# Three buffers each for the two halves of an expert weight chunk, requests paced by the cut, and the slot addresses computed later

## The diff under test

`HE` goes from 6 to 3. `lo` gets three buffers of its own instead of overwriting the raw chunk, and most weight requests wait for the cut of the slot's former chunk instead of TensorE's use of it. In the stage between mixer and experts, the rows of `x1d` are stored ahead of the slot scatters, VectorE computes the slot addresses behind the gain and shift, two cuts and the remainder of block 1's rows, one more cut goes ahead of block 0's hidden product, and the order of fill-in matmuls (`keep_running`), of one router product, of ScalarE's `z_T` and of a table load changes.

```diff
-RE, HE = 12, 6
+RE, HE = 12, 3
...
-        hi_e = [at("hi_e0", [P, CH], F32R, 136)] + hi_m + lo_m + [at("hi_e5", [P, CH], F32R, 168.5)]
-        lo_e = [at(f"lo_r{s}", [P, CH], F32R, RAW_KB[s]) for s in range(RE)]
+        hi_e = [at("hi_e2", [P, CH], F32R, 136)] + hi_m
+        lo_e = [at("lo_e2", [P, CH], F32R, 168.5)] + lo_m
...
-                sp.wait_ge(chunk_used, b * 12 + (q - RE + 1))
+                if isinstance(b, int) and SPLIT <= b * 12 + q - RE < GU:
+                    sp.wait_ge(chunk_used, b * 12 + q - RE + 1)
+                else:
+                    sp.wait_ge(lo_ready, cuts_to(b, q - RE))
                 fetch(q, src)
...
-            sp.wait_ge(chunk_used, nblk * 12 + (6 - RE + 1))
+            sp.wait_ge(lo_ready, cuts_to(nblk, 6 - RE))
...
             fetch_rows(P, gidx, x1n)
+            for t in range(NT):
+                pool.wait_ge(x1_ready, t + 1)
+                pool.dma_start(x1d_v[t], x1[:, t]).then_inc(x1_out, 16)
+            pool.wait_ge(x1_out, 16 * NT)
+
             pool.wait_ge(slots_clear, 16)
             pool.wait_ge(dest_ready, 1)
...
-            for t in range(NT):
-                pool.wait_ge(x1_ready, t + 1)
-                pool.dma_start(x1d_v[t], x1[:, t]).then_inc(x1_out, 16)
             pool.wait_ge(slots_out, 16 * 2 * NT)
             pool.dma_start(slots, slotd.rearrange("(s i) c -> s (i c)", s=P)).then_inc(slots_in, 16)
             pool.wait_ge(slots_in, 16)
-            pool.wait_ge(x1_out, 16 * NT)
...
             transpose_z(3)
+            router_logits(3)
...
-            keep_running(5)
-            router_logits(3)
-            keep_running(27)
+            keep_running(24)
...
-                    h_, l_ = hi_e[q % HE], lo_e[q % RE]
+                    h_, l_ = hi_e[q % HE], lo_e[q % HE]
...
-                    if q % HE < SPLIT and q >= SPLIT:
-                        act.wait_ge(chunk_used, q % HE + 1)
+                    if q >= GU:
+                        act.wait_ge(chunk_used, (q - GU + 2) % HE + 1)
...
+            z_T(NT - 1)
             deviation(NT - 1, lnv, 4 * NT, lsd)
-            z_T(NT - 1)
...
-            act.activation(warm, cst[:, 36:37], ACT.Silu)
...
-            body(1, 0, GU, GU + DN, skip=SPLIT, prev=False, prev2=False)
+            body(1, 0, GU, GU + DN, skip=HE, prev=False, prev2=False)
...
             order_experts()
-            slot_addresses()
...
             cut_e(0, GU + 1)
             fetched_lo()
+            slot_addresses()
+            cut_e(0, GU + 2)
             dve.wait_ge(silu_done, 1)
             dve.tensor_tensor(he, he, two_banks(2), ALU.mult).then_inc(he_ready, 1)
-            cut_e(0, GU + 2)
```

More of the change, by code:

```diff
@@ L887, in _ @@
                     mm.then_inc(wo_used, 1)
+            router_logits(1)
+            router_logits(2)
+            transpose_z(3)
+            router_logits(3)
             def keep_running(times):
@@ L892, in keep_running @@
                     pe.matmul(ps[:, 5], fold, hi_e[0][:, 0:512], start=True, stop=True)
-            router_logits(1)
-            router_logits(2)
-            transpose_z(3)
             pe.wait_ge(fold_set, 3)
             pe.wait_ge(hi_ready, NM + 1)
-            keep_running(5)
-            router_logits(3)
-            keep_running(27)
+            keep_running(24)
             pe.wait_ge(sel_ready, 1)
@@ L966, in first_block @@
                     if c < SPLIT:
-                        h_, l_ = hi_e[c % HE], lo_e[c % RE]
+                        h_, l_ = hi_e[c % HE], lo_e[c % HE]
                         pe.wait_ge(row_hi, c + 1)
@@ L1590, in cut_e @@
                 dve.wait_ge(hi_ready, cuts_to(b, q))
-                dve.tensor_tensor(lo_e[q % RE], raw_e[q % RE], hi_e[q % HE].bitcast(F32), ALU.subtract).then_inc(lo_ready, 1)
+                dve.tensor_tensor(lo_e[q % HE], raw_e[q % RE], hi_e[q % HE].bitcast(F32), ALU.subtract).then_inc(lo_ready, 1)
             cut_e(0, 0)
```

## What the kernel has to compute

```python
def grouped_moe(x2d, router_w, w_gu, w_dn):        # 512 tokens x 1024, 16 experts, top 2
    probs = jax.nn.softmax((x2d @ router_w).astype(jnp.float32), axis=-1)
    ...                                            # best group of 4, then the top 2 experts in it
    dest = jnp.zeros((n_slots,), jnp.int32).at[order].set((pad_start[sorted_e] + rank).astype(jnp.int32))
    ...
    def expert_block(args):
        xb, e = args
        a, b = jnp.split(xb @ w_gu[e], 2, axis=-1)
        return (jax.nn.silu(a) * b) @ w_dn[e]
    ...
    return jnp.einsum('nk,nkd->nd', gate_w.astype(x2d.dtype), y_slots)

def reference(...):
    ...
        x = layer_norm(ALPHA * x + h, ln_mix_g[l], ln_mix_b[l])
        m = grouped_moe(x.reshape(B * S, D), router_w, expert_w_gate_up[l], expert_w_down[l])
        x = layer_norm(ALPHA * x + m.reshape(B, S, D), ln_ffn_g[l], ln_ffn_b[l])
```

## Baseline

| what | value |
| --- | --- |
| time, median of 3 runs | 1007.76 us (1007.33 to 1011.07) |
| profiled execution: its time, its span | 1007.76 us, 1005.9 us |
| granted TensorE clock, mean | 0.968 |
| PE, DVE, ACT busy | 930.9, 819.9, 614.1 us (93%, 82%, 61%) |
| chain that ended last | PE 72%, DVE 18%, issue 4%, ACT 4%, DMA 2% |
| 600 to 700 us | PE 99.25, DVE 94.85, ACT 82.91 us of 100; DMA share 1.02, 415 GB/s |

### One profiled run, no edit

The page is one execution under the profiler, slowest core; times in us unless marked ns, Lnnn a source line. Parts: engine busy times, 40 slices in busy tenths (PEclk is TensorE's granted clock), DMA queues, the critical chain, the costliest instruction groups (busy, mean ns, idle before and its releaser), DMA issues.

```text
span 1005.9 us, 11981 instructions
## 1 busy us (share of the span) xinstructions
PE 930.9 (93%) x4409; PEld 751.5 (75%) x4409; DVE 819.9 (82%) x757; ACT 614.1 (61%) x572; POOL 220.2 (22%) x95
## 2 busy tenths in 40 slices
PE   8999999999999999999999999999999999998610
PEld 6788797778888788578788878887888887666410
DVE  3488849675876565899899989998998988999758
ACT  3323435353572334468887888788877777889521
POOL 1300000000000101321307030721250003376315
PEclk9999999999999999999999999999999999999765
DMA  9732212213134645789999999999999999999242
GB/s 295 216 108 84 84 42 84 84 48 107 63 135 175 255 164 203 262 315 416 416 409 417 417 416 411 418 417 414 411 418 400 393 391 405 419 417 391 83 167 84
DMA packets 71139, 273.00 MB, mean 271 GB/s; under 512 B 6826, under 2 KB 26430, under 8 KB 53168
## 3 DMA queue, kind: packets, MB, share of 16 engines
q1 hardware_dynamic: 63488, 252.79, 64.5%
q0 software_dynamic: 7600, 19.51, 5.6%
HBM read 264.56 MB, written 15.79 MB: 279 GB/s over the span
## 4 chain that ended last, share of the span: by engine, by line
PE 72%; DVE 18%; issue 4%; ACT 4%; DMA 2%; SPq 0%; DVEq 0%; ACTq 0%; POOLq 0%
PE ps L1005 22%; PE ps L1038 16%; PE ps L608 9%; PE ps L613 9%; PE ps L609 8%; DVE lo_r L1591 7%; PE ps L935 2%; DVE ot L1573 1%; ACT sc L1137 1%; PE ps L643 1%; PE ps L670 1%; ACT hi_e L1229 1%; DMA raw_m<-in_w_in 1%; ACT hi_m L1080 1%; PE ps L922 1%
## 5 line engine op out<-in xcount | busy, mean ns | idle before, releaser
L1591 DVE TENSOR_TENSOR lo_r<-raw_e,hi_e 128x2048 fp32r<-128x2048 f32 x66 | 148.0, 2279 | 3.5 <-ACT hi_e L1229 3.5
L1005 PE MATMUL ps<-lo_r,xeh 128*128 128x512 f32 x512 | 141.9, 399 | 6.3 <-DVE lo_r L1591 4.8
L1229 ACT ACTIVATE hi_e<-raw_e 128x2048 fp32r<-128x2048 f32 x66 | 123.2, 1912 | 2.3 <-DMA raw_e<-in_expert_w_down 2.1
L1005 PEld LDWEIGHTS ps<-lo_r,xeh 128*128 128x128 f32 x512 | 95.2, 190 | 35.7 <-DVE lo_r L1591 16.6
L1591 DVE TENSOR_TENSOR lo_r<-raw_e,hi_m 128x2048 fp32r<-128x2048 f32 x51 | 115.1, 2280 | 0.1
L608 PE MATMUL ps<-xh,hi_m 128*128 128x512 f32 x288 | 114.7, 398 | 0.0
L609 PE MATMUL ps<-xl,hi_m 128*128 128x512 f32 x288 | 112.5, 391 | 0.0
L527 POOL DMA_INDIRECT yd<-ye,slots x13 | 72.9, 5610 | 134.4 <-ACT ye L1289 98.0
L1376 DVE TENSOR_TENSOR lo_m<-raw_m,hi_m 128x2048 fp32r<-128x2048 f32 x27 | 61.8, 2290 | 49.3 <-ACT hi_m L1080 49.2
L1229 ACT ACTIVATE hi_m<-raw_e 128x2048 fp32r<-128x2048 f32 x51 | 95.7, 1910 | 4.1 <-PE ps L975 4.1
L1409 DVE SCALAR_TENSOR_TENSOR cacc<-hg,cwt,cacc 128x512 f32<-128x512 f32 x120 | 82.2, 744 | 0.0
(11 more groups left out here) (346 smaller groups left out, 1881.3 us busy)
## 6 DMA issues: line engine op xcount, KB each, us to landing
raw_e<-in_expert_w_gate_up SPq DMA_DIRECT2D x117, 1024.0 KB, 15.1
raw_e<-in_expert_w_down SPq DMA_DIRECT2D x36, 1024.0 KB, 15.8
raw_m<-in_expert_w_down SPq DMA_DIRECT2D x32, 1024.0 KB, 15.7
raw_m<-in_w_in SPq DMA_DIRECT2D x20, 1024.0 KB, 5.3
raw_m<-in_expert_w_gate_up SPq DMA_DIRECT2D x19, 1024.0 KB, 15.8
raw_m<-in_w_o SPq DMA_DIRECT2D x4, 1024.0 KB, 5.0
yt<-yd SPq DMA_DIRECT2D x4, 1024.0 KB, 8.2
gtab<-grow POOLq DMA_DIRECT2D x3, 768.0 KB, 8.7
```

Of the source, the lines that this page charges most:

```text
L1005: mm = pe.matmul(ps[:, k], rows_[:, c], cols[:, k * 512:(k + 1) * 512], start=(c == 0 and n == 0), stop=(c == GU - 1 and n == len(pairs) - 1))
L1229: act.activation(hi_e[q % HE], raw_e[q % RE], ACT.Copy).then_inc(hi_ready, 1)
L1591: dve.tensor_tensor(lo_e[q % RE], raw_e[q % RE], hi_e[q % HE].bitcast(F32), ALU.subtract).then_inc(lo_ready, 1)
```

## A guess before measuring

TensorE and VectorE, both nearly full in the expert blocks, were taken as the bound. 1007.8 + 1 (start) + 9 (gather wait) + 1 (clock) + 8 (blocks) = 1026.8 us, stated as 1025 for overlap, range 1012 to 1038.

## Measured

The edit cost 2.8% of the run time.

The changed kernel took 1037.65 us (median of 4 runs, 1036.56 to 1037.97), the kernel before beside it 1008.67 us: a ratio of 1.0283, 95% interval 1.026 to 1.0306. It is 29 us slower, 0.35 us inside the upper end of the range that was forecast.

A forecast was written before the change was run, and what follows sets the result against it.

The forecast's parts named there:

- allowance for overlap: Whole kernel: some of the summed delays overlap, so the sum of 1026.8 us was stated as 1025 us.
- The late gather: Start of the expert blocks: block 2's gather goes out at about 455.4 us, not 440.2; TensorE waits about 9 us.
- The start: Ahead of block 0's hidden product: some 2.5 us added, about 1.5 us saved by the earlier router product; 1 us in sum.
- The lower clock behind the pauses: Behind TensorE's pause at block 2's gather: 1 us added for a lower granted clock.
- The blocks: Expert blocks: late cuts stall 1.7 us in three places and lose about 1 us four times; together about 8 us.
- The other side: DMA engines, full 460 to 930 us: if the true limit, more lead brings about 1000 us; faster by over 0.5%: 0.07.

## Review

### Why the direction and both causes were right, and the sizes were not

**What caused the loss.** The kernel took 29.0 us longer (ratio 1.0283), from two separate causes. First, three instead of six buffers for the rounded half of the weight chunks: this edit alone cost 13.8 us (1020.85 against 1007.03 us). Second, the changed order of work between mixer and experts: this alone cost 16.3 us (1023.35 us), and putting only the slot addresses and scatters back into the changed kernel took the loss from 29.0 to 19.9 us. The forecast of 1025 us was 12.7 us short, and that its range held the result by 0.35 us was luck: three of its terms and its allowance for overlap were together some 13 us too small, and its wait at the gather was 2 us too large.

**The late gather: right in mechanism, 6.8 us against a forecast of 9.** The prediction read that VectorE's work moved ahead of the slot addresses filled 15 us, so that the gather of block 2 would go out at 455.4 us and TensorE would wait for it. It went out at 457.2 us, its rows were there at 466.5 us, and TensorE paused for 6.8 us. The wait was shorter since TensorE itself came to that transpose at about 459.8 us and not at 455. The path is long because three small transfers follow one another: 7.1 us from the last scatter's issue to its landing, 5.3 us for reading the table back, 9.2 us for the gather. The Trainium skill, "DMA: Bandwidth & Descriptors", section "Anatomy of one DMA", puts the fixed cost of a GpSimd transfer at about 2.0 us and says that the wait for the write's receipt dominates, above all where the target is HBM. The trace agrees for the four scatters of 1 KB issued from 437.0 to 441.1 us, which took 2.1 to 2.3 us while the DMA engines were nearly idle (share 0.03). The last two, at 442.4 and 443.6 us, took 5.6 and 7.1 us: a batch of weight requests began at 442.49 us, and the share was 0.88 from 444 to 446 us. For such transfers the measured figures decide.

**The start: mis-sized, 1 us forecast, 4.2 us measured by the profile.** The prediction set 2.5 us for VectorE's added work against 1.5 us saved by the earlier router product. The added work was sized well: from the ranks' matmul to block 0's hidden transposes the time grew from 41.4 to 44.1 us, by 2.7 us, about the cut moved ahead (2.28 us) and a wait of 0.58 us for ScalarE. The saving was not there: the ranks' matmul came 1.5 us later in the changed kernel's profile, and the router order alone measured no gain (1.0005, 0.9991 to 1.0018). The matmuls that had kept TensorE running ahead of the last router product were gone, TensorE stood still for 1.1 us, and the granted clock from 379 to 384 us was 0.50, the lower of its two levels (1.2 GHz), instead of 0.77. The 16 router products then took 3.6 us instead of 1.9, so that they began 1.5 us earlier and ended no earlier (383.2 against 383.0 us). VectorE had the selection ready only 0.2 us later than before, at 389.75 us; but TensorE was still at the 24 fill-in matmuls behind the router product, which took 8.3 us where 27 had taken 6.4, and this made the 1.5 us.

**The lower clock behind the pauses: mis-sized, 1 us forecast, about 3.4 us measured.** There were two pauses, and the prediction counted one. After 4.0 us without work at block 0's hidden transposes the granted clock was 0.57 from 436 to 440 us, and block 1's gate and up lost 1.5 us; after the 6.8 us pause it was 0.75 from 467 to 474 us, and the down product behind it lost 1.9 us. In the first stretch a 512-column matmul began every 415 ns, in a warm one every 227 ns. The Trainium skill, "TensorE: Matmul & The Clock Gate", section "Wait — 56ns, not 53.3ns?", gives 426.7 ns at 1.2 GHz and 215.7 ns at 2.4 GHz for this size; the trace agrees within some 5%.

**The blocks: right in mechanism, 8 us forecast, 13.8 us measured.** The forecast's own terms, three times 1.7 us and four times 1 us, make 9.1 us and not 8. The prediction said that with three buffers the cut of the third down chunk waits for the last gate chunk and stands ahead of the silu, so that VectorE's last down cut comes late for TensorE, 1.7 us at three passages from a small to a large block. The profile shows 1.9 us there. The term that was mis-sized is the other passage, from a large to a small block: 1.0 us forecast, 1.9 us measured, four times. There the cut of the small block's third chunk also waits, until TensorE has done the last down chunk. It stands ahead of the rounding of the hidden rows, so VectorE's remainder of these rows begins 4.5 us behind their transposes instead of 2.2, and the cuts behind it come late. Seven passages at 1.9 us are 13.3 us. With four buffers, one more, the loss was gone (1007.80 against 1007.03 us): the cut then waits for one chunk earlier and is done when the silu is due.

**Nothing overlapped.** The prediction took 1.8 us off its sum because parts might hide one another. No such gain shows: the two causes measured alone give 30.1 us and together 29.0 us, a difference within the intervals, and the seven passages cost 13.2 us in the timeline of the changed kernel as in that with only three buffers.

**The other side did not come.** The prediction named earlier weight requests as the way to about 1000 us, as the DMA engines were full from 460 to 930 us. A gate and up chunk took 7.3 us from issue to landing instead of 15.1. But ScalarE had waited for weight loads only some 2.7 us between 500 and 850 us in the kernel before, and that was all there was to gain there. The earlier requests were not run by themselves; that they cost or gain nothing that can be measured follows from the two causes making up the whole loss.

### What to carry to other kernels

How many buffers a cut needs is read where its engine has another job in program order: here the silu of a block stands behind a cut, and what counts is that this cut is done before TensorE releases the silu; three buffers cost 13.8 us, four nothing that could be measured. An address computation of 4.4 us deserves its early place when three small transfers in a row hang behind it, even if its first use is 39 us away. A delay that leaves TensorE idle can cost more than its length: behind pauses of 4.0 and 6.8 us the work lost 1.5 and 1.9 us more at the lower clock. The stalls of at most 1.6 us in the blocks showed no such loss: the granted clock from 500 to 900 us was 1.00.

### What the runs showed of the hardware that was not expected

A median landing time of 15.1 us for a 1 MB load told of a queue, not of a need: with only the buffers cut to three and the same requests it fell to 9.1 us while the kernel got slower and its loads came at a lower rate (401 GB/s instead of 411 from 500 to 900 us). And the granted clock of one stretch varies between profiles: from 379 to 384 us it was 0.77 in the profile of the kernel before, and 1.00 in those with three and four buffers, where TensorE's instructions are the same. Each kernel was profiled once, so whether the kernel or the execution makes this difference is not shown.
